# All residual updates of a tail pass ahead of the norms, the first tiles after a norm taken chunk by chunk, and the final norm spread over three engines

## The diff under test

In a tail pass VectorE does all 48 updates before any norm, and ScalarE all squares and roots before any shift. The first three FFN tiles go through chunk 0, then chunk 1, then chunk 2; the slot plan follows that order. In the mixer's first step ya of each chunk comes right behind xa of that chunk, through the ring of banks "gate", and xa of the next step takes ya's place between the gates. In the final norm 5 of 16 tiles (kt = 2, 5, 8, 11, 14) of each chunk are scaled by ScalarE and multiplied by GpSimd; the root goes from PSUM to SBUF first, and VectorE's 11 tiles read it there.

```diff
+HEAD = 3
+def ffn_order(q):
+    ts = [q * 8 + tl for tl in range(ffn_nk(q))]
+    if q == 0:
+        return [(t, c) for c in range(3) for t in ts[:HEAD]] + [(t, c) for t in ts[HEAD:] for c in range(3)]
+    return [(t, c) for t in ts for c in range(3)]
...
+            for c, (t0, W) in enumerate(CH):
+                pool.wait_ge(*S["fcp"].at(c))
+                for kt in range(2, 16, 3):
+                    pool.wait_ge(*S["fgx"].at(kt, c))
+                    pool.tensor_tensor(out=x[:, kt, t0:t0 + W], in0=x[:, kt, t0:t0 + W], in1=rstd[:, t0:t0 + W],
+                                       op=ALU.mult).then_inc(*S["finp"].inc(kt, c))
...
-                bk = take("main", ("ya", l, n, c), S["gel"].at(l, n, c))
+                bk = take("main" if n else "gate", ("ya", l, n, c), S["gel"].at(l, n, c))
...
             def stage_ab(l):
-                xa(l, 0)
+                for c in range(3):
+                    xa(l, 0, c)
+                    ya(l, 0, c)
                 for n in range(8):
                     for c in range(3):
                         gates(l, n, 2 * c)
                         gates(l, n, 2 * c + 1)
-                        ya(l, n, c)
-                    if n < 7:
-                        xa(l, n + 1)
+                        if n:
+                            ya(l, n, c)
+                        else:
+                            xa(l, 1, c)
+                    for c in range(3):
+                        if 0 < n < 7:
+                            xa(l, n + 1, c)
...
(ScalarE, tail_pass)
                     root(tag, c, 16)
-                    if c and to is not None:
-                        shift(*to, c - 1)
-                if to is not None:
-                    shift(*to, 2)
+                    if to is None:
+                        t0, W = CH[c]
+                        for kt in range(2, 16, 3):
+                            act.wait_ge(*S["sq"].at(tag, kt, c))
+                            act.activation(out=x[:, kt, t0:t0 + W], in_=x[:, kt, t0:t0 + W], func=AF.Identity,
+                                           scale=pvc("fn", 0, kt), bias=cst[:, 2:3]).then_inc(*S["fgx"].inc(kt, c))
+                for c in range(3):
+                    if to is not None:
+                        shift(*to, c)
+                    else:
+                        t0, W = CH[c]
+                        act.wait_ge(*S["bc"].at(tag, c))
+                        act.activation(out=rstd[:, t0:t0 + W], in_=ps[:, bank_of[(tag, c)], 0:W], func=AF.Copy,
+                                       scale=1.0).then_inc(*S["fcp"].inc(c))
...
(VectorE)
-                    if c == 1 and kt == 3:
+                    if c == 0 and kt == 3:
                         norm_prep(tag, 2)
...
-                    if c:
-                        after(c - 1, to)
-                after(2, to)
+                for c in range(3):
+                    after(c, to)
...
-                dve.wait_ge(*S["bc"].at(("fn", 0), c))
-                for kt in range(16):
+                dve.wait_ge(*S["fcp"].at(c))
+                for kt in [k for k in range(16) if k % 3 != 2]:
...
-                                             in1=ps[:, bank_of[(("fn", 0), c)], 0:W], op0=ALU.mult,
+                                             in1=rstd[:, t0:t0 + W], op0=ALU.mult,
```

## The program it belongs to

```python
h = _rmsnorm(x, norm_mix) * (1 + scale1) + shift1
u = h @ w_in
xa, ya, xb, xc = jnp.split(u, [D_A, 2 * D_A, 2 * D_A + D_B], axis=-1)
xa = _dwconv(xa, conv_a_w, conv_a_b, 2, 1)
ha, h_last = _rg_lru(xa.astype(jnp.float32), h0, lru_wa, lru_ba, lru_wx, lru_bx, lru_lam)
out_a = (ha * jax.nn.gelu(ya.astype(jnp.float32))).astype(x.dtype)
...
x = x + gate1 * (m @ w_out)
h = _rmsnorm(x, norm_ffn) * (1 + scale2) + shift2
g_, up = jnp.split(h @ w_gu, 2, axis=-1)
x = x + gate2 * ((jax.nn.silu(g_) * up) @ w_down)
...
y_prompt = _rmsnorm(xp, final_norm)
```

## The kernel as it stood

| | us |
|---|---|
| timed runs | 3761.42, 3965.71, 4280.83 (median 3965.71) |
| the profiled execution | 3779.64, span of the slowest core 3778.1 |
| TensorE busy in that span | 3490.8 (92%) |
| VectorE, ScalarE, GpSimd busy | 1350.0, 877.9, 166.0 |
| mean granted TensorE clock of the cores | 0.979 to 0.983 |
| granted clock from 725 to 790 us (first pass outC and norm) | 0.84 |

### One profiled run, no edit

How to read it: one execution, slowest core, us unless ns; L and a number is a source line. 1 busy time by engine, 2 the same in 40 slices (tenths; PEclk the granted TensorE clock), 3 DMA queues, 4 the chain that set the end, 5 groups by cost and what they waited for, 6 DMA issues and landing times.

```text
span 3778.1 us, 56590 instructions; the slowest of 8 cores (3747.3 to 3778.1 us)
## 1 busy us (share of the span) xinstructions
PE 3490.8 (92%) x22898; PEld 1950.2 (52%) x22898; DVE 1350.0 (36%) x1942; ACT 877.9 (23%) x1383; POOL 166.0 (4%) x318
## 2 busy tenths in 40 slices
PE   1399899979999999999997989997999999999996
PEld 1255555545555555555544555554555555555553
DVE  1567614641303021120346772364130313121226
ACT  2277422340000000000037872234000000000003
POOL 0000000000000000000000000000000000000000
PEclk9999899989999999999998999998999999999998
DMA  9757755479594665647372344334333333343423
GB/s 211 126 100 126 154 106 114 91 129 168 90 157 82 108 105 90 113 80 119 70 175 53 61 79 111 78 69 79 63 60 62 62 60 64 57 67 56 68 45 113
DMA packets 67069, 361.03 MB, mean 96 GB/s; under 512 B 7808, under 2 KB 14336, under 8 KB 33024
## 3 DMA queue, kind: packets, MB, share of 16 engines
q0 software_dynamic: 45216, 304.21, 47.5%
q1 hardware_dynamic: 21600, 53.21, 4.2%
HBM read 640.51 MB, written 21.05 MB: 175 GB/s over the span
## 4 chain that ended last, share of the span: by engine, by line
PE 87%; DMA 5%; DVE 4%; issue 2%; another core or an unknown queue 1%; ACT 1%; SPq 0%; DVEq 0%; ACTq 0%; POOL 0%; POOLq 0%
PE ps L413 85%; DMA sb_wr<-ws 2%; DMA sb_x<-xT 1%; PE ps L461 1%; DMA sb_wr<-pstr 1%; DVE sb_x L1329 1%; ACT sb_hb L778 1%; PE ps L443 1%; DVE sb_x L1150 1%; DVE sb_x L1104 0%; DMA sb_m<-ws 0%; DVE sb_m L1115 0%; DVE sb_x L1146 0%; DVE sb_x L1130 0%
## 5 line engine op out<-in xcount | busy, mean ns | idle before, releaser
L413 PE MATMUL ps<-sb_hb,sb_wr 128*128 128x512 bf16 (+1 forms) x7776 | 1438.8, 346 | 19.5 <-DVE sb_m L1223 7.9
L413 PEld LDWEIGHTS ps<-sb_hb,sb_wr 128*128 128x128 bf16 x7776 | 762.7, 99 | 669.7 <-issue 37.6
L413 PE MATMUL ps<-sb_m,sb_wr 128*128 128x512 bf16 (+1 forms) x4488 | 839.6, 345 | 0.5 <-DMA sb_wr<-ws 0.4
L1130 DVE SCALAR_TENSOR_TENSOR sb_x<-ps,sb_modv,sb_x 128x512 f32<-128x512 f32 (+1 forms) x768 | 505.7, 661 | 510.3 <-PE ps L413 488.2
L1347 DVE TENSOR_TENSOR sb_m<-sb_m,ps 128x512 bf16<-128x512 f32 (+1 forms) x264 | 158.2, 599 | 1393.8 <-PE ps L413 1387.5
L1000 ACT ACTIVATE sb_m<-ps 128x512 f32<-128x512 f32 (+1 forms) x264 | 138.9, 526 | 2104.0 <-PE ps L413 2104.0
L413 PE MATMUL ps<-sb_hb,sb_m 128*128 128x512 bf16 (+1 forms) x3360 | 613.7, 345 | 13.4 <-ACT sb_hb L778 7.1
L413 PEld LDWEIGHTS ps<-sb_m,sb_wr 128*128 128x128 bf16 x4488 | 427.6, 98 | 359.7 <-issue 15.6
L413 PEld LDWEIGHTS ps<-sb_hb,sb_m 128*128 128x128 bf16 x3360 | 328.2, 98 | 293.5 <-issue 19.1
L413 PE MATMUL ps<-sb_m 128*128 128x512 bf16 (+1 forms) x2016 | 375.1, 345 | 0.0
L413 PEld LDWEIGHTS ps<-sb_m 128*128 128x128 bf16 x2016 | 193.0, 98 | 158.3 <-issue 2.3
(11 more groups left out here) (111 smaller groups left out, 1423.2 us busy)
## 6 DMA issues: line engine op xcount, KB each, us to landing
sb_wr<-ws POOLq DMA_DIRECT2D x173, 1024.0 KB, 10.4
sb_m<-ws POOLq DMA_DIRECT2D x83, 1024.0 KB, 10.2
sb_x<-xT SPq DMA_DIRECT2D x32, 640.0 KB, 21.9
sb_wr<-ws POOLq DMA_DIRECT2D x16, 768.0 KB, 7.8
sb_x<-xs SPq DMA_DIRECT2D x16, 640.0 KB, 10.9
sb_wr<-pstr POOLq DMA_DIRECT2D x8, 1024.0 KB, 8.0
xs<-sb_x SPq DMA_DIRECT2D x32, 256.0 KB, 5.6
yT<-sb_x SPq DMA_DIRECT2D x32, 256.0 KB, 2.3
```

Source lines behind the costliest of these rows:

```text
L413: ins = pe.matmul(out, lt, rh, start=(i == 0), stop=(i == len(pairs) - 1))
L1130: dve.scalar_tensor_tensor(out=x[:, ft, t0:t0 + W], in0=ps[:, bank, 0:W], scalar=modc(l, gate, ft, CJ[c]), in1=x[:, ft, t0:t0 + W], op0=AL ...
```

## Measured

The edit cost 1.2% of the run time.

The change made the kernel slower: ratio to the kernel before 1.0125, 95% interval 1.007 to 1.018, some 47 us. The timed runs were 3811.69, 3814.47, 4000.96, 4267.38 and 4287.45 us, and 3761.42, 3770.49, 3965.71, 4277.82 and 4280.83 us before; in the long ones the cores of a die ran at a lower granted clock, whatever the kernel, and the ratio leaves them out. The profiled execution took 3814.47 us (3779.64 before).

A forecast was written before the change was run, and what follows sets the result against it. TensorE was taken to bound the kernel except at the four norm boundaries, where it waits. Savings of 18 + 9 + 2 + 4 = 33 us off about 3768 gave 3735 us, range 3710 to 3768.

The forecast's parts named there:

- 9 us at each of the two FFN boundaries: Tail passes before both FFNs: updates ahead of norms bring the first FFN weight block earlier, 9 us saved at each.
- The stop of 10.1 us for squares: Layer 1, boundary before the FFN: TensorE's single wait for squares of the third chunk, claimed to go with all updates first.
- 0.65 us for a tile of the norm: VectorE's norm of chunk 0, ahead of the third chunk's updates: 16 tiles taken at 0.65 us each.
- three tiles on chunk 0 then give 21 us of work: Start of the FFN: three tiles on chunk 0 keep TensorE busy 21 us while the other chunks are normed.
- The forecast's warning: Slow case: weight blocks land 10 us apart and both head tiles wait; with slow GpSimd tiles, 3778 us; no separate chance.
- net 4 us: Final norm: VectorE drops 15 of 48 multiplies, about 8.6 of 27.6 us; less ScalarE's extra passes, 4 us gained.
- The strongest way to a slow end: Slow case at the end: GpSimd needs over 2 us per 512-column tile; with late weight blocks, 3778 us; no separate chance.
- the ya products fill waits between chunks: Layer 1's mixer: ya fills waits between chunks and leaves work out of the later stretch, 9 us saved.
- Layer 0's mixer, 2 us won: Layer 0: of TensorE's 9.2 us wait for the convolution after xa, only the last ya covers about 2 us.

## Looking back

### Why the prediction was wrong

The forecast was 3735 us, 33 us less than before: 18 us won at the two FFN boundaries, 9 and 2 at the mixers, 4 at the end. The kernel ran 1.25% slower, some 47 us. Two costs make up the measured outcome, each shown by taking it out: behind the head of three tiles TensorE waited for weight blocks in the first FFN (24 us), and the sharing of the final norm made the end longer (21.6 us). The forecast had the first at nothing and the second as a gain. What is left nearly cancels: 15.4 us won at the FFN boundaries against 9.4 and 4.0 us lost in the mixers of layers 1 and 0 and 2 us in the first FFN.

- **All updates ahead of the norms: the mechanism was right, and the size nearly.** The forecast had 9 us at each of the two FFN boundaries. With this part alone the kernel took 0.9948 of its time before; the boundaries gave 8.5 us in layer 0 and 6.1 in layer 1, of which each FFN gave back 2 us. The stop of 10.1 us for squares went, as said, and the first weight block came in time. (The forecast's 0.65 us for a tile of the norm was a mean over tiles of 512 and 256 columns; one of 512 took 0.74.)
- **The step that failed most: "three tiles on chunk 0 then give 21 us of work".** They did, but the forecast counted only the weight blocks of these three tiles. In layer 0 each of the first four tiles also brings two modulation blocks (1 MB of weights each, for the scale, shift and gate vectors), which give TensorE 0.9 us of work where a tile's block gives some 18. The head holds three of five slots until its chunk 2, and two modulation blocks held the others. No block was issued from 759.4 to 817.6 us; then TensorE waited 5.3 to 5.5 us for block after block, 22.6 us from 712 to 960 us (16.2 + 6.4). The first FFN took 1183.9 us in place of 1157.8. In plain tile order it took 1159.8, and with the head kept and the modulation blocks three tiles later 1159.9, though the queue stood as long there: the cause is the head and the modulation blocks together, neither the order nor the standing queue alone. The forecast's warning named blocks that land 10 us apart; they came some 6.3 us apart, and their number was the trouble. In layer 1, which has no modulation blocks, the same head saved 1.0 to 1.8 us (1112.9 to 1113.7 us in the six kernels with it, 1114.7 with the updates alone): that was all it had to win.
- **The step at the end failed in sign: "net 4 us" gained, 21.6 us lost.** The forecast subtracted a third of VectorE's tiles and took those left at their old duration. Beside GpSimd a 512-column tile took 1.50 us, without it 0.74; with GpSimd's share given back to VectorE, which then had 15 tiles more, the end came 7.9 us sooner. ScalarE's 15 scaling passes, which the forecast named as a deduction, cost 12.0 us, since they stood between the squares of one chunk and the next and ahead of the root's copy; the copies cost 1.7. The strongest way to a slow end was named (over 2 us a tile on GpSimd), but GpSimd took 1.69 us and VectorE's own tiles were what grew. The Trainium skill, "SBUF — State Buffer", section "Who interferes with whom", says that a VectorE instruction with two SBUF inputs contends with a GpSimd instruction that reads SBUF, since the second input comes through the shared read interface. The trace agrees: the change moved the root from PSUM to SBUF, and in 22.2 us VectorE and GpSimd finished 15 tiles each, five of GpSimd's being 256 columns wide. Whether VectorE would have been spared with one input left in PSUM was not tried, so the port as the cause is argued and not shown; that GpSimd's work at the same time is the cause is shown.
- **"the ya products fill waits between chunks", 9 us at layer 1's mixer: wrong by about 20.** Against the kernel with the updates alone, layer 1 took 10.7 us longer from the tail pass to its FFN (93.2 + 556.3 against 81.6 + 557.2). ya took the next place of another ring of PSUM banks, which are handed out in turn, and in layer 1 that was the bank that holds the spread root of chunk 2; it waited 9.4 us until the last tile of the norm. With the ring moved on by one that wait went, and the gates started 11 us sooner. But even so nothing is won: with the updates alone, ya behind the gates as before, the gates start after 81.6 us and the FFN 557.2 later; with ya ahead and the bank moved it is 82.2 and 556.6. The 8.7 us of ya (twice 3.5 and 1.7 us of matmuls) were not left out of the later stretch: they had been hiding ScalarE's work between the gates, and without them TensorE waited 7.0 us there, a wait that the kernel with the updates alone does not have. The forecast counted a wait filled and did not look at the one uncovered.
- **Layer 0's mixer, 2 us won: wrong in sign.** The stretch took 543.7 and 543.2 us in the two kernels with ya behind the gates, and 547.7 to 551.2 in the six with ya ahead, so 4 to 8 us were lost; the cores of one kernel differ by more than that (539.6 to 560.1 before), so the size is loose. The waits of TensorE after the change, 175 to 225 us, show where: the wait for the convolution after xa, 9.2 us before, fell to 7.6, and one of 6.2 us for ScalarE, as in layer 1, came behind the first gates.

```profile
PE ps L433 <- ACT sb_x L827: 7.6, 1, 7.6
PE ps L433 <- ACT sb_x L821: 6.2, 1, 6.2
```

### What to carry to other kernels

Reordering work over a longer stretch also holds its buffers longer: count what else must pass through the slots before they are free, not only the blocks of the reordered tiles, and how much work each block gives for its transfer. Work moved forward into one wait leaves a hole where it was; look at what it hid there, and at which bank's owner it now waits for. An engine's help counts at its price beside the helper: time VectorE's tile with GpSimd at work, and place the helper's passes where no chain runs through that engine.

### What the runs showed that I had not expected

- VectorE's 512-column multiply with both tensors in SBUF took 1.50 us in the mean beside a GpSimd multiply of the same size (1.69 us), and 0.74 us when GpSimd was idle, as much as with the root in PSUM; 48 tiles alone ended sooner than 33 with help.
- A weight queue that stands for 58 us between two issues cost 24 us where two of its five slots held modulation blocks (0.9 us of matmuls each), and nothing where they held two more tiles' weights (some 18 us each). The blocks that TensorE waited for came some 6.3 us apart (827.5 to 833.9, 847.6 to 853.9 us), so a block with less work than that leaves TensorE waiting.
- Fifteen ScalarE passes of 9.8 us in all (7.2 and 2.6 us) cost 12.0 us of the end, more than their own time, on an engine busy 23% of the span.
